# Block products with seven multiplications for the second MLP matrix, over two groups and four output tiles at once

**Profiler page.** One profiled execution on the slowest core, in us unless ns is written; L12 is line 12 of the kernel. 1 busy time (PEld: TensorE's weight loads), 2 busy tenths in 40 slices (PEclk: granted clock), 3 DMA queues, 4 the chain that ended last, 5 costly groups with the idle time before them and its releaser, 6 DMA issues. The chain is left out here.

```text
span 678.8 us, 14055 instructions
## 1 busy us (share of the span) xinstructions
PE 667.7 (98%) x5515; PEld 642.8 (95%) x5515; DVE 406.4 (60%) x778; ACT 328.7 (48%) x666; POOL 304.7 (45%) x374
## 2 busy tenths in 40 slices
PE   8999999999999999999989999999999999999996
PEld 5999999999998689999989999999999999999995
DVE  7756656486663645769885653745545537455346
ACT  6766666777655424546363523425325234253122
POOL 4556244454364224325793533534434334243317
PEclk9999999999999999999989999999999999999999
DMA  6457553564739924422739976848755335242003
GB/s 228 153 182 233 147 156 90 129 169 135 202 101 357 352 72 147 153 63 96 203 91 310 248 202 186 230 144 210 226 165 167 105 125 157 92 155 64 1 1 132
DMA packets 57431, 108.28 MB, mean 160 GB/s; under 512 B 6164, under 2 KB 21556, under 8 KB 56598
## 3 DMA queue, kind: packets, MB, share of 16 engines
q1 hardware_dynamic: 46022, 90.90, 39.9%
q0 software_dynamic: 4480, 12.59, 10.9%
q10 hardware_dynamic: 6864, 3.90, 1.9%
HBM read 101.76 MB, written 30.77 MB: 195 GB/s over the span
## 5 line engine op out<-in xcount | busy, mean ns | idle before, releaser
L806 POOL TENSOR_TENSOR w_lo<-w_raw,w_hi 128x256 fp32r<-128x256 f32 x144 | 123.0, 894 | 146.7 <-ACT w_hi L935 146.6
L2014 PE MATMUL acc<-h_hi,w_hi 128*128 128x288 f32 (+1 forms) x416 | 128.8, 310 | 1.1 <-DVE h_lo L1411 0.4
L2014 PE MATMUL acc<-h_lo,w_hi 128*128 128x288 f32 (+1 forms) x416 | 119.6, 288 | 0.0
L2014 PE MATMUL acc<-h_hi,w_lo 128*128 128x288 f32 (+1 forms) x416 | 119.6, 287 | 0.0
L1951 DVE TENSOR_TENSOR res<-res,acc 128x256 f32<-128x256 f32 x96 | 37.7, 434 | 76.0 <-PE acc L2413 76.0
L2014 PEld LDWEIGHTS acc<-h_hi,w_hi 128*128 128x128 f32 x416 | 78.6, 189 | 3.3 <-DVE h_lo L1411 1.8
L2413 PE MATMUL acc<-m_hi,w_lo 128*128 128x256 f32 (+1 forms) x384 | 79.2, 287 | 0.0
L2413 PE MATMUL acc<-m_hi,w_hi 128*128 128x256 f32 (+1 forms) x384 | 79.1, 287 | 0.0
L2413 PE MATMUL acc<-m_lo,w_hi 128*128 128x256 f32 (+1 forms) x384 | 79.1, 287 | 0.0
L2014 PEld LDWEIGHTS acc<-h_lo,w_hi 128*128 128x128 f32 x416 | 78.6, 189 | 0.3
L2014 PEld LDWEIGHTS acc<-h_hi,w_lo 128*128 128x128 f32 x416 | 78.2, 188 | 0.0
(11 more groups left out here) (425 smaller groups left out, 1928.4 us busy)
## 6 DMA issues: line engine op xcount, KB each, us to landing
w_raw<-weights SPq DMA_DIRECT2D x42, 512.0 KB, 3.5
block_sums<-weights SPq DMA_DIRECT2D x24, 512.0 KB, 5.2
raw_a<-weights SPq DMA_DIRECT2D x28, 256.0 KB, 4.6
block_sums<-weights POOLq DMA_DIRECT2D x12, 512.0 KB, 7.5
block_sums<-block_sums POOLq DMA_DIRECT2D x12, 512.0 KB, 6.6
raw_b<-weights SPq DMA_DIRECT2D x24, 256.0 KB, 4.9
raw_c<-weights SPq DMA_DIRECT2D x22, 256.0 KB, 3.3
w_raw<-weights SPq DMA_DIRECT2D x18, 256.0 KB, 3.2
```

Of the source, the lines that this page charges most:

```text
L806: op = pool.tensor_tensor(w_lo[:, slot, part], w_raw[:, stage, part], w_hi[:, slot, part].bitcast(F32), ALU.subtract)
L2014: mm = pe.matmul(out, w[:, slot, cols(k)], x[:, ks[k], halves(hf)], start=(fresh and k == 0 and pas == 0), stop=last)
```

**Timings so far.**

| what | value |
|---|---|
| median of 3 runs | 679.13 us (676.64 to 680.79) |
| the profiled execution's own time, its span | 680.66 us, 678.8 us |
| granted TensorE clock, mean | 0.995 |
| TensorE busy | 667.7 us (98%) in 5515 matmuls |
| VectorE, ScalarE, GpSimd busy | 60%, 48%, 45% |
| moved by DMA | 108.28 MB, mean 160 GB/s |

**Reference program.**

```python
def layer_norm(x, g, b):
    ...
    return ((xf - mu) * lax.rsqrt(var + LN_EPS) * g + b).astype(x.dtype)

h = layer_norm(DEEPNORM_ALPHA * h + mixed @ w_out, ln1_g, ln1_b)
f = jnp.square(jax.nn.relu(h @ w_ff1)) @ w_ff2        # w_ff1 1024 x 4096, w_ff2 4096 x 1024, float32
h = layer_norm(DEEPNORM_ALPHA * h + f, ln2_g, ln2_b)
```

**Change tried.** The down products of groups 1 to 6 become seven block products for eight: one item takes two groups (1 and 2, 3 and 4, 5 and 6) and four of the eight output tiles, so that a pair of groups has two items, `j` 0 and 1. The product over both groups of the pair collects in one PSUM bank per output tile. VectorE forms three sums of blocks of the hidden tiles for each pair of them (`pair_sum`), and the split into high part and rest is done in four steps (`pair_high`, `pair_low`). The weight sums for these products are formed in DRAM as well: 48 sums instead of 24, of which 31 are started in the stages before the rounds instead of 14. The order of the items is a fixed list; a split weight part now serves 12 matmuls everywhere, the ring of split parts has 8 places instead of 11, that of raw blocks 12. Buffers are laid out anew. The core of the diff:

```diff
-PARTS = 2 * PRODUCTS + 2 * FG
-W_AT = (8, 9, 10, 4, 5, 6, 7, 0, 1, 2, 3)
+RING_PARTS, RAW_PARTS = 2 * RING, 12
+W_AT = (4, 5, 6, 7, 0, 1, 2, 3)
...
-    block_sums = nc.dram_tensor("block_sums", (ROUNDS, 4, P, 2, PART), F32, kind="Internal").ap()
+    block_sums = nc.dram_tensor("block_sums", (2 * ROUNDS, 4, P, 2, PART), F32, kind="Internal").ap()
...
+        ORDER = [("up", 2, 0), ("up", 2, 1), ("down", 1, 0), ("up", 3, 0), ("down", 1, 1), ("up", 3, 1),
+                 ("up", 4, 0), ("up", 4, 1), ("down", 3, 0), ("up", 5, 0), ("down", 3, 1), ("up", 5, 1),
+                 ("up", 6, 0), ("up", 6, 1), ("down", 5, 0), ("up", 7, 0), ("up", 7, 1), ("down", 5, 1),
+                 ("last", 7, 0)]
...
+        DOWN_ORDER = ((0, 3, 1, 2, 4, 5, 6), tuple(range(PRODUCTS)))
+        DOWN_PARTS = (((0, 0), (3, 0), (1, 0), (0, 1), (3, 1), (1, 1)) + tuple((x, g) for x in (2, 4, 5, 6) for g in (0, 1)),
+                      tuple((x, g) for x in range(PRODUCTS) for g in (0, 1)))
...
+        SUM_GROUPS = [("up", 2), ("down", 1), ("down", 2), ("up", 3), ("up", 4), ("down", 3), ("down", 4), ("up", 5),
+                      ("up", 6), ("down", 5), ("down", 6), ("up", 7)]
...
-        SUM_UNITS = (5, 7, 9, 11, 13, 15, 17, 19, 21, 23, 31, 33, 35, 37)
-        SUM_ITEMS = range(2, 2 + 4 * ROUNDS - len(SUM_UNITS))
+        ALL_SUMS = 4 * len(SUM_GROUPS)
+        SUM_UNITS = (*range(4, 23), 25, 28, *range(30, 40))
+        SUM_STEP = PRODUCTS
...
-            return item_of(i)[1] % 2 == 0
+            it, x = PART_LIST[i]
+            if ORDER[it][0] == "down":
+                return x[1] == 1 or x[0] == 0
+            return x not in (2, 5)
...
+        def down_bank(it, x, m):
+            second = (s_bank[0], s_bank[1]) if up_index(it) % 2 == 0 else (o_bank, acc[:, 2])
+            return ((acc[:, 0], acc[:, 1]), second, (t_bank, acc[:, 3]))[(0, 1, 0, 2, 0, 1, 0)[x]][m][:, 0:EVEN]
+        def inner(x, g, p):
+            tile = FG * (1 - g) + p
+            if x in (0, 5):
+                side = LEFT if x == 0 else RIGHT
+                return m_hi[:, tile, side], m_lo[:, tile, side]
+            if x in (3, 1):
+                side = LEFT if x == 3 else RIGHT
+                return m_hi[:, tile + 2, side], m_lo[:, tile + 2, side]
+            y = {4: 0, 2: 1, 6: 2}[x]
+            return n_hi[:, y, 2 * g + p, :], n_lo[:, y, 2 * g + p, :]
...
-            def hidden_rest(n, j):
-                t, p = divmod(n, 2)
-                m = FG * ((STRASSEN + t) % 2) + 2 * p + j
-                dve.wait_ge(hid_hi_done, FG * STRASSEN + 2 * n + j + 1)
-                dve.tensor_tensor(m_lo[:, m, :], hid[:, j, :], m_hi[:, m, :].bitcast(F32),
-                                  ALU.subtract).then_inc(hid_lo_done, 1)
...
+            def pair_sum(v, step):
+                b = pair_tiles(v)
+                if step == 0:
+                    dve.wait_ge(hid_squared, pair_squared(v))
+                    dve.wait_ge(hid_lo_done, parts_of(v))
+                    dve.tensor_tensor(t_sum0[:, 0:2, :], b[:, :, RIGHT], b[:, 0, :].rearrange("p (s c) -> p s c", s=2),
+                                      ALU.subtract).then_inc(t_summed, 1)
+                else:
+                    dve.wait_ge(t_summed, 4 + 3 * v + step)
+                if step == 1:
+                    dve.tensor_tensor(t_sum0[:, 2, :], t_sum0[:, 0, :], b[:, 1, RIGHT], ALU.subtract).then_inc(t_summed, 1)
+                if step == 2:
+                    dve.scalar_tensor_tensor(t_sum0[:, 3, :], t_sum0[:, 2, :], -1.0, b[:, 1, LEFT], ALU.mult,
+                                             ALU.subtract).then_inc(t_summed, 1)
+            def pair_low(v, step):
+                g, p, b = 1 - (v // 2) % 2, v % 2, pair_tiles(v)
+                tile = FG * g + p
+                dve.wait_ge(hid_hi_done, parts_of(v) + step + 1)
+                if v >= SUMMED_PAIRS:
+                    op = dve.tensor_tensor(h_lo[:, p:p + 3:2, :], b, h_hi[:, p:p + 3:2, :].bitcast(F32), ALU.subtract)
+                elif step == 0:
+                    op = dve.tensor_tensor(m_lo[:, tile:tile + 3:2, LEFT], b[:, :, LEFT],
+                                           m_hi[:, tile:tile + 3:2, LEFT].bitcast(F32), ALU.subtract)
+                elif step == 1:
+                    op = dve.tensor_tensor(m_lo[:, tile + 2, RIGHT], t_sum0[:, 0, :],
+                                           m_hi[:, tile + 2, RIGHT].bitcast(F32), ALU.subtract)
+                elif step == 2:
+                    op = dve.scalar_tensor_tensor(m_lo[:, tile, RIGHT], b[:, 1, RIGHT], -1.0,
+                                                  m_hi[:, tile, RIGHT].bitcast(F32), ALU.mult, ALU.subtract)
+                else:
+                    k = 2 * (1 - g) + p
+                    op = dve.tensor_tensor(n_lo[:, :, k, :], t_sum0[:, 1:4, :], n_hi[:, :, k, :].bitcast(F32),
+                                           ALU.subtract)
+                op.then_inc(hid_lo_done, 1)
...
+            def add_down(it, x, m):
+                kind, g, j = ORDER[it]
+                at = used(it, (x, 1)) - 1 + m
+                row, side = {0: (0, LEFT), 3: (0, LEFT), 1: (1, RIGHT), 4: (1, RIGHT), 2: (0, RIGHT), 5: (0, RIGHT),
+                             6: (1, LEFT)}[x]
+                tile = res[:, 2 * j + 4 * row + m, side]
+                dve.wait_ge(half_done, at)
+                if x in (3, 4, 5):
+                    dve.wait_ge(acc_dve, down_read(it, {3: 0, 4: 1, 5: 2}[x], m))
+                dve.tensor_tensor(tile, tile, down_bank(it, x, m),
+                                  ALU.add if x < 4 else ALU.subtract).then_inc(acc_dve, 1)
...
-                    for m in range(DOWNS):
-                        for hf in range(2):
-                            dve.wait_ge(half_done, HALF0 + STEPS * t + 2 * PRODUCTS + 2 * m + hf + 1)
-                            dve.tensor_tensor(res[:, m, halves(hf)], res[:, m, halves(hf)],
-                                              acc[:, 2 * (m % 2) + hf, 0:WIDE[hf]], ALU.add).then_inc(acc_dve, 1)
-                        if m in (2, 3):
-                            hidden_rest(n, m - 2)
-                        part_rest(PARTS * t + 2 * PRODUCTS + m + 8)
...
+                        for y, (x, g2) in enumerate(DOWN_PARTS[j]):
+                            if g2:
+                                for m in range(2):
+                                    add_down(it, x, m)
+                            rest_to(i + y + 5)
+                rest_to(ALL_PARTS - 1)
...
+            def down_blocks(it, i, x, g):
+                whi, wlo = part_at(i)
+                first = g == 0 and x in (0, 1, 3)
+                again = x not in (0, 1, 3)
+                for m in range(2):
+                    out = down_bank(it, x, m)
+                    for f in range(2):
+                        hi, lo = inner(x, g, f)
+                        w = slice(2 * P * f + P * m, 2 * P * f + P * (m + 1))
+                        pe.matmul(out, whi[:, w], hi, start=(first and f == 0), stop=False, skip_group_check=again)
+                        pe.matmul(out, whi[:, w], lo, start=False, stop=False, skip_group_check=again)
+                        mm = pe.matmul(out, wlo[:, w], hi, start=False, stop=(g == 1 and f == 1), skip_group_check=again)
+                    if g or m:
+                        mm.then_inc(half_done, 1)
...
-                    pe.wait_ge(hid_lo_done, FG * (STRASSEN + t))
-                    for m in range(DOWNS):
-                        i = PARTS * t + 2 * PRODUCTS + 2 * (m // 2)
-                        pe.wait_ge(*lo_count(i))
-                        pe.wait_ge(*lo_count(i + 1))
-                        if m == 1:
-                            pe.wait_ge(up_added, 3 * n + 3)
-                        if m >= 2:
-                            pe.wait_ge(acc_dve, DOWN0 + 2 * DOWNS * t + 2 * (m - 1))
-                        down_parts(i, m % 2, (STRASSEN + t - 1) % 2, 2 * (m % 2))
+                            up_product(n, x, i + x)
+                    else:
+                        for y, (x, g2) in enumerate(DOWN_PARTS[j]):
+                            pe.wait_ge(*lo_count(i + y))
+                            if j == 0:
+                                v = 2 * (g - 1 + g2) + 1
+                                pe.wait_ge(hid_lo_done, parts_of(v) + {0: 1, 3: 1, 1: 2, 5: 3}.get(x, 4))
+                            if x == 0 and g2 == 0:
+                                pe.wait_ge(acc_dve, DVE_AT[it])
+                            if x == 1 and g2 == 0:
+                                pe.wait_ge(up_kept, 4 * (n - 1))
+                                pe.wait_ge(up_added, 3 * (n - 1))
+                            if x == 3 and g2 == 0:
+                                pe.wait_ge(up_added, 3 * (n - 1) + 1)
+                            if x in (2, 4, 5, 6) and g2 == 0:
+                                pe.wait_ge(acc_dve, down_read(it, {2: 0, 4: 2, 5: 1, 6: 4}[x], 1))
```

(123 more changed lines are left out.)

378 lines of the change are left out of this document (194 added, 184 removed).

**Forecast.** The prediction took TensorE as the limit, busy for 30.00 of 30 us where the change acts, with VectorE still fitting at about 80%. Its sum was 679.1 - 17.9 + 6 = 667 us, range 660 to 679 us.

**Effect.** Run time went up by 1.4%.

The changed kernel takes 688.54 us, median of 4 runs (685.49 to 689.99), against 678.36 us before: ratio 1.0142 (1.0093 to 1.019), slower by 1.4%. The range of the prediction ended at 679 us. The profiled execution is the fastest of the four, 685.49 us with a span of 683.7 us, at a mean clock of 0.998; the other three show 0.996, 0.992 and 0.991.

The account below looks back on a forecast made before the run.

Parts of the forecast that it names:

- The gain: In the down products of six groups, 1,152 matmuls become 1,008; the 144 removed, at 124 ns each, save 17.9 us.
- The rounds' waits: First column half of each group pair: product 4 waits for product 2's bank, three times; estimated at 2 to 6 us.
- The cause named: Product 4 reuses product 2's bank after two additions: 0.6 us at best, perhaps 2 us behind a backlog, three times.
- The entrance: Ahead of the rounds, VectorE also prepares the first two hidden pairs; estimated to cost 1 to 3 us.
- Nothing for the early stages: The prediction's sum has no term for the stages before the entrance of the MLP.
- The transfers in the rounds: 28 blocks of 256 KB per 41.7 us plus sums, about 275 GB/s; 280 GB/s had left TensorE fully busy.
- The way to the other side: VectorE or block transfers late at nearly every product, about 0.15 us over 168 parts; 690 us; slower by over 1%: 0.12.

**Why the prediction was wrong.**

The prediction was 667 us, faster; measured were 688.54 us, slower by 1.4%. The main cause is a cost on which its sum put no time: the 48 weight sums that DMAs form in DRAM, of which 31 instead of 14 are formed ahead of the rounds. With 15 sums there, four groups of sums left out and all else as changed, the kernel takes 672.75 us, 0.9916 (0.989 to 0.9942) of the kernel before and 15.8 us under the changed one. That is still above 667 us, because the waits in the rounds were also larger than forecast.

- **The gain: 144 matmuls at 124 ns, 17.9 us.** Right. Where nothing waits, the rounds' items take 10.5 us for 84 matmuls and 21.2 us for 168, 0.125 to 0.126 us each. Yet the rounds as a whole became shorter by only 4.8 us (270.5 to 265.7).
- **The rounds' waits: 2 to 6 us.** Mis-sized; they are 13.1 us. The cause named, product 4 waiting until the bank of product 2 is read, is there three times at 0.79 us, 2.4 us together. The larger part was missed: the low half of a weight that VectorE forms only after the sums and splits of the pair of hidden tiles just finished, a wait of 1.4 us in the first item of each pair of groups, three times. With that work on 32 of 272 columns in two of these items, they went from 24.35 to 22.46 us, 1.9 us each. About 5 of the 13.1 us belong to neither and are spread over smaller waits. A busy share of 77% over 90 us said nothing of the 14 us in such an item in which VectorE has no gap of over 0.1 us.
- **The entrance (from the end of the first group's up products to the first product of the rounds): 1 to 3 us, from VectorE's preparation of the first two pairs.** The step that failed. It lost 6.1 us, and not from that work: with the work cut to 32 columns the loss shrank by 0.5 us, and with the full work but four sum issues at the entrance instead of nine it takes 49.1 us, 2.7 us less than in the kernel before (of which by the clock, 0.97 in that one and 1.00 here, up to 1.7 us). Two things fail there, both through the sums.

  GpSimd stands still in its order until a sum has landed, 23.9 us in all, and the weights behind it come late; with an eighth of the bytes that is 8.1 us, and the down products at the entrance take 26.1 us instead of 31.9.

  And VectorE is held: of its 17 instructions that touched no PSUM bank and began at the entrance, in the eight kernels, while GpSimd issued a sum with subtractions right behind it, 15 ended only after those subtractions (one took 3.94 us instead of 0.43). With an eighth of the bytes the holds sum to 16.9 us instead of 11.6, and the entrance as a whole still takes 58.7 us. Over eight kernels it takes 49.1 us without a hold, 51.8 and 52.3 us with one, 57.4 to 58.7 us with four. How the loss divides between the two is known only roughly: of the changed kernel's waits there, 3.5 us come right behind a hold and 3.1 us behind late weights.

  The Trainium skill, "SBUF — State Buffer", section "SBUF: two separate sides", has a GpSimd instruction and a VectorE instruction that is in a mode with two ports, or that has two SBUF inputs (this against a GpSimd instruction that reads SBUF), exclude one another: the one that starts first keeps the ports for the whole of it, the other waits. The traces agree that VectorE waits; the measured hold covers not one GpSimd instruction (0.9 us) but the whole chain of four, and once of eight.
- **Nothing for the early stages.** The step that was left out: 3.3 us. From 60 to 90 us the DMA share rose to 0.93 and TensorE was busy for 27.64 of 30 us; with 15 sums, or with all sums at an eighth of their bytes, it is 30.00 of 30 again. Here it is the bytes, a load of weights beside them took 11.33 us where 3.8 is the median, and GpSimd, which stands in its order until a sum has landed: 10.2 us from 55 to 80 us, 0.3 us with an eighth of the bytes.
- **The transfers in the rounds, 275 GB/s, would not hold TensorE back.** Right: 288 GB/s at a share of 0.96 with TensorE at 30.00 of 30 us.
- **The way to the other side: VectorE or the blocks late at nearly every product, 690 us.** The time nearly came, by chance; the mechanism did not: most products had no wait, and the loss sat mainly in three items and ahead of the rounds.

By spans: 678.8 - 17.9 + 13.1 + 3.3 + 6.1 + 0.3 = 683.7 us, the profiled run. That is 4.9 us, where the medians are 10.2 us apart, because the profiled run of the kernel before is 2.3 us above its median and that of the changed kernel 3.1 us below. Both go with the granted clock. In the profiled run of the kernel before it was 0.995, with a fall at the entrance after TensorE had waited for VectorE for 1.9 us; in that of the changed kernel it was 0.998, and 0.991 to 0.996 in the three runs without a trace. The kernel with the just-finished pair on 32 columns shows such a fall, at the place where TensorE had just waited for VectorE for 2.4 us:

```profile
355.00:360.00 5.00, 3.10 (x24) 2.88 (x24) 1.59 (x3) 3.68 (x5) 3.15 (x5) 1.00 1.01 276
360.00:365.00 5.00, 4.46 (x25) 4.49 (x26) 3.55 (x10) 3.49 (x6) 1.90 (x3) 0.70 0.93 263
```

With a mean clock of 0.70 over the second 5 us, a part of it at 1.2 GHz and the rest at 2.4, 25 matmuls ran; the changed kernel's profiled run, whose clock stayed at 1.00 there, had 38. The six runs with 15 early sums, whose entrance has neither delay, stay between 0.996 and 0.998 and within 1.1 us of one another. That the changed kernel's slower runs fell at the same place is likely but not shown.

Left open: how the loss at the entrance divides exactly between the holds and the late weights, and why subtractions behind an issue hold VectorE at the entrance and not in the rounds.

**What to carry to other kernels.**

When a change saves time on the bounding engine by operands prepared elsewhere, put the preparation into the sum: how many transfers, which engine issues them, where in its order, and what stands behind it; here this cost more than half of the gain of 17.9 us before the faster stage had begun. And size a feeding engine over the stretch between two deadlines, not over a round: 77% on average was no gap of over 0.1 us for 14 us in every first item of a pair of groups.

**What the runs showed of the hardware that was not expected.**

A VectorE instruction that begins during GpSimd's issue of a DMA can be held for the whole chain of GpSimd instructions behind the issue: 3.94 us for 0.43, 6.82 us for 0.29. It takes both, the issue and the chain. In the eight traces 278 VectorE instructions began during one of the 222 sum issues that no GpSimd instruction follows within 0.2 us, and none took over 0.1 us longer than the shortest of its operation and shape; of the 1254 that touched no PSUM bank and began in a chain of two or more `w_lo` subtractions without such an issue ahead of it, none took over 0.7 us longer, which is less than one subtraction (0.9 us). Of the nine that read or wrote a PSUM bank and began at the entrance during an issue with a chain behind it, none was held.

It isn't always so. In the rounds 16 instructions that touched no PSUM bank began during an issue with two subtractions behind it, and none was held. And with 15 early sums an issue at 340.05 us was followed by eight subtractions, yet there it was mainly GpSimd that gave way, eight in 10.26 us instead of 6.6, while VectorE went on with instructions of 1.8 us (1.3 at the shortest for the second):

```profile
339.42 1.83 DVE L1942 SCALAR_TENSOR_TENSOR t_sum<-t_sum,res 128x1088 f32<-128x1088 f32 x1
341.18 1.82 DVE L2010 TENSOR_TENSOR t_lo<-t_sum,t_hi 128x1088 fp32r<-128x1088 f32 x1
342.92 0.45 DVE L1926 TENSOR_SCALAR relu<-acc 128x288 f32<-128x288 f32 x1
```

```profile
340.05 0.80 POOL L929 DMA_DIRECT2D block_sums<-block_sums  x1
340.62 10.26 POOL L883 TENSOR_TENSOR w_lo<-w_raw,w_hi 128x256 fp32r<-128x256 f32 x8
```

In this case VectorE's instruction was running before the issue began. The Trainium skill, "SBUF — State Buffer", section "Who interferes with whom", puts it that issue order, not the shape of the operation, decides who blocks. Counted from the DMA issue the two cases agree with it: VectorE's 339.42 us stands ahead of 340.05, and its 362.77 behind 362.50. Counted from the first subtraction (363.11 us) the held one does not, and the 16 in the rounds, which began after an issue and were not held, show that the order is not all.

At the entrance an accumulating DMA from DRAM to DRAM landed in 4.3 to 5.0 us with 64 KB and in 5.4 to 7.2 us with 512 KB (medians of its two kinds), and its issue kept GpSimd for 0.8 to 1.1 us with either. An eighth of the bytes saved a fifth to a third of its latency there and nothing of its issue. The packets did not become fewer with the bytes: GpSimd's queue moved 11776 packets in that kernel and 8704 in the changed one.
